# Unread matmuls in TensorE's waits between the last residual add and the first expert pair, two ring slots released with half of the projection

## The chip, the cores and the metric

The kernel runs on one core of one Trainium2 chip. The metric is the device time of one execution, in microseconds.

## What is computed

The trunk of a decoder with two layers, 512 tokens of 1024 features, all in f32. Each layer is a mixer (layer 0: gated MLP and forgetting attention, layer 1: sliding-window attention and a convolution), an output projection added to the residual `h`, a mixture of experts, and an embedding that is gated and added. What the change touches:

```
h = h + mix
m = rmsnorm(h, norm_ffn[i]).reshape(B * S, D)
h = h + hierarchical_moe(m, ...)          # top 1 of 4 groups, then top 2 of its 8 experts
gate = jax.nn.sigmoid(rmsnorm(h, ple_norm[i]) @ ple_w_gate[i])
h = h + gate * (p[i] @ ple_w_proj[i])
```

An expert is `silu(x @ w_gate) * (x @ w_up) @ w_down` with 256 hidden features; its three weights are 1 MB each, so a layer's experts are 96 MB.

## The kernel before

Tokens are worked in four row tiles of 128 (`t` 0 to 3). Each engine has its own program, written out by hand and ordered by semaphores.

**Weights.** All large weights pass through a ring of 12 slots of 1 MB (`ring`), filled in a fixed order by SyncE. Load n waits until its slot is free, which `released(n - 12)` names: the slots of the output projection (`out0`, `out1`, four items, two for each half of the columns) by `proj_done` 8, that is after all eight pieces of it. Item k of a layer's experts (`moe`) comes six to a pair of experts: two gates, two ups, two downs. Of pair 2 the first three items don't go through the ring but into three areas that are free then (`extra`, in the tiles work and aT), by `extra_sp` after the first twelve loads: it waits for the turn of all four row tiles (`turned`), for the store of all four (`x_stored`), and for the third for the logits. After that the loads of the ring go on, and each waits for the experts' matmuls (`gates_done`, `gateup`, `down_hi`).

**From the last residual add to the first pair.** `out_last_pe` gives TensorE's order: turn of tile 0, projection of tile 3's left half, turns of tiles 1 and 2, logits of tiles 0 and 1, projection of tile 3's right half (L560), logits of tile 2 (L1283), turn of tile 3 (L542, which waits for VectorE's L483), logits of tile 3. A turn is eight transposes of 128x128 into PSUM, from which ScalarE (L441) and VectorE (L447) fill aT. `route_dve` chooses groups and experts from two tiles' logits at a time. `router_pe` turns the embedding (`embed_pe`, L1787), waits for `chosen` and sums ranks (L1293). VectorE makes selection matrices (L1419), `ids_pe` multiplies token numbers with them (L1433), and from these VectorE has row numbers. GpSimd gathers a pair's rows from x_rows in DRAM (L1476), where ScalarE has stored the normed tiles (L461). `turn_x_pe` turns the 128 gathered rows (L1462), VectorE scales them (L1548), and `pair_pe` multiplies with the gates and ups of two experts (L1513: 64 instructions, the first 32 of them for the gates) and then with the downs (L1539). Row numbers of the later pairs are made behind pair 0 and 1.

**After the experts.** GpSimd scatters a pair's results to y_rows (L1487). ScalarE waits for the last scatter, issues the loads of two tiles of them (L1761), and then copies the first four pieces of the embedding's projection (L1812) out of PSUM; TensorE has room for four and waits for these copies with the other four (`project_pe`, L1804). VectorE adds the results (L1773), ScalarE squares a tile and takes the root (L422, L424), and TensorE turns it and multiplies (`ple_pe`, L1826).

An f32 matmul shows as two instructions in the trace, a transpose as one.

Of the kernel before, what the change touches and what calls it, by code (L numbers as in the profile page):

```python
# [34 lines left out]
P = 128  # L35
# [37 lines left out]
def build(nc, a, out):  # L73
    with ExitStack() as ctx:
# [377 lines left out]
        def norm_act(act, chain, u):  # L452

            if u % 3 == 1:
                for t in (0, 1, 2):
                    square_act(act, chain, u, t)
                for t in range(NT):
                    if t == NT - 1:
                        square_act(act, chain, u, t)
                    act.wait_ge(xn_ready, NT * u + t + 1)  # L460
                    act.dma_start(x_rows[P * t:P * (t + 1), :], xn[:, t, :]).then_inc(x_stored, 16)  # L461
                    copy_aT_act(act, u, t)
                return
            for t in range(NT):
                square_act(act, chain, u, t)
                if u == 0 and t >= 1:
                    if t == 1:
                        cols_act(act, chain)
                    copy_aT_act(act, u, t - 1)
            for t in range(NT - 1 if u == 0 else 0, NT):  # L470
                copy_aT_act(act, u, t)
# [84 lines left out]
        def out_part_pe(pe, l, t, n, c0, c1):  # L556
# [6 lines left out]
            if c1 == KC:  # L563
                last.then_inc(proj_done, 1)

        def out_last_pe(pe, l):

            u = 3 * l + 1
            turn_pe(pe, u, 0)
            pe.wait_ge(h_ready, 3 * NT * l + (2, 1)[l])  # L570
            out_part_pe(pe, l, 3, 0, 0, KC)
            turn_pe(pe, u, 1)
            turn_pe(pe, u, 2)
            logits_pe(pe, l, 0)
            logits_pe(pe, l, 1)
            out_part_pe(pe, l, 3, 1, 0, KC)
            logits_pe(pe, l, 2)
            turn_pe(pe, u, 3)
            logits_pe(pe, l, 3)

        def out_pe(pe):
# [651 lines left out]
        chosen, ranked = sem("chosen"), sem("ranked")  # L1233
        most_ready = sem("most_ready")
        pos_ready = sem("pos_ready")
        x_stored = sem("x_stored")
        sel_ready, placed, ids_ready = sem("sel_ready"), sem("placed"), sem("ids_ready")
        xg_loaded = [sem("xg_loaded0"), sem("xg_loaded1")]
        xg_lo, xg_turned = sem("xg_lo"), sem("xg_turned")
# [46 lines left out]

        def router_pe(pe, l):
            embed_pe(pe, l)

            pe.wait_ge(chosen, 2 * (l + 1))  # L1290
            for t in range(NT + 1):
                for s in range(min(t + 1, NT)):
                    last = pe.matmul(PS[:, 5, 32 * t:32 * (t + 1)], (upper if s == t else ones_b)[:, :],  # L1293
                                     both_b[:, s, :], start=(s == 0), stop=(s == min(t, NT - 1)))
            last.then_inc(ranked, 1)
# [194 lines left out]
                bounds_check=2 * SEQ - 1, oob_is_err=False).then_inc(y_stored[q], 16)  # L1490

        def pairs_pool(pool, l):
            pool.wait_ge(x_stored, 16 * NT * (l + 1))
            for g in range(3):
                x_load_pool(pool, l, g)
            for g in range(PAIRS):
                if g + 3 < PAIRS:
                    x_load_pool(pool, l, g + 3)
                y_store_pool(pool, l, g)
# [118 lines left out]

            eng.wait_ge(cold[l]["stored"], 16 * UNITS_OVER)

        def extra_sp(sp, l):

            sp.wait_ge(turned, NT * (3 * l + 2))
            sp.wait_ge(x_stored, 16 * NT * (l + 1))
            for x, (src, c) in enumerate(extra_items[l]):
                if x == 2:
                    sp.wait_ge(logits_done, NT * (l + 1))
                sp.dma_start(extra[x].rearrange("p (c n) -> p c n", c=c), src).then_inc(extra_loaded, 16)

        def over_sp(sp, l):  # L1630
            s = cold[l]
# [225 lines left out]
        def released(n):  # L1857


            for l in range(DEPTH):  # L1860
                k = n - first[f"out{l}"]
                if 0 <= k < 4:
                    return proj_done, 8 * (l + 1)
                k = n - first[f"pproj{l}"]
                if 0 <= k < 5:
                    return (gate_done if k else emb_done), 8 * (l + 1)
                k = n - first[f"moe{l}"]
                if 0 <= k < RING_ITEMS:
                    if k < 12:
                        return expert_released(l, k // 6, k % 6)  # L1870
                    k += len(extra)
                    return expert_released(l, k // 6, k % 6)
            k = n - first["even_in"]
            if 0 <= k < 10:
                return z_done, NT * (k // 2 + 1)
            k = n - first["odd_q"]
            return (z1_done, NT) if k < 2 else (z1_done, 2 * NT) if k < 3 else (c_done, 4) if k < 5 else (c_done, 8)
# [50 lines left out]
        def _(sp):  # L1928
# [11 lines left out]
            for l in range(DEPTH):  # L1940
                m0 = first[f"moe{l}"]
                while n < m0 + SLOTS:
                    if n == SLOTS:
                        pads_sp(sp)
                    if l == 1 and n == first["odd_a"] + SLOTS:
                        shift_sp(sp, 0)
                        shift_sp(sp, 1)
                    if l == 1 and n == first["out1"] + SLOTS:
                        shift_sp(sp, 2)
                        shift_sp(sp, 3)  # L1950
                    load(n)
                    n += 1
                extra_sp(sp, l)
                while n < m0 + 27:
                    load(n)
                    n += 1
                with sp.Fori(2, STEPS - 1) as it:
                    for x in range(SLOTS):
                        k = x % 6
                        w, c = (("moe_w_gate", KC), ("moe_w_up", KC), ("moe_w_down", 2))[k // 2]  # L1960
                        e = bass.ds(4 * it + 2 + 2 * (x // 6) + k % 2, 1)

                        s_, v_ = expert_released(l, 2 * it - 1 + x // 6, k)
                        sp.wait_ge(s_, v_)
                        sp.dma_start(slot(m0 + 3 + x, c), a[w][l, e].rearrange("e (p c) f -> p (e c) f", p=P)
                                     ).then_inc(slot_loaded[(m0 + 3 + x) % SLOTS], 16)
                n = m0 + 3 + SLOTS * (STEPS - 1)
                while n < m0 + RING_ITEMS:
                    load(n)
                    n += 1  # L1970
                over_sp(sp, l)
                while n < first[f"pgate{l}"] + 4:
                    load(n)
                    n += 1

                sp.wait_ge(rows_loaded_y[1], 32 * (l + 1))
# [6 lines left out]
        def _(act):  # L1983
# [3 lines left out]
            for l in range(DEPTH):  # L1987
# [15 lines left out]
                u = 3 * l + 2  # L2003
                for t in range(2):
                    y_load_act(act, l, t)
                project_act(act, l, range(0, 4))
                square_act(act, chain, u, 0)
                project_act(act, l, range(4, 8))
# [54 lines left out]
        def _(pe):  # L2063
            pe.wait_ge(const_ready, 1)
            for l in range(DEPTH):
                (even_pe, odd_pe)[l](pe)
                router_pe(pe, l)
                ids_pe(pe, l, 0)
                ids_pe(pe, l, 1)
                for b in range(2):  # L2070
                    turn_x_pe(pe, l, 0, 0, b)
                pair_pe(pe, l, 0, 0, True, (2, 3))
# [97 lines left out]
```

## Time and profile before

| | us |
|---|---|
| three runs | 1236.36, 1240.10, 1240.57; median 1240.1 |
| profiled execution | 1239.04 |
| its span | 1237.3 (1.7 less) |
| TensorE busy in the span | 1090.4 (88%) |
| DMA engines | 280.47 MB, mean 227 GB/s |
| mean granted clock | 0.964 of 2.4 GHz |

The views differ in what they tell. The page gives shares of the whole span. The chain of waits follows back from the last instruction what released what. The timeline gives each instruction with the idle time before it, and the windows give the granted TensorE clock of a stretch: 1.00 is 2.4 GHz, 0.50 is 1.2 GHz.

### The profile page before, as it was taken

To read this page: it belongs to the slowest core of one execution; us is meant where nothing else is said; L and a number is where in the kernel's file an instruction comes from. 1 tells how busy PE (TensorE), PEld (TensorE's weight loads), DVE (VectorE), ACT (ScalarE), POOL (GpSimd) and SP (SyncE) were. 2 spreads that over 40 slices of the span, in tenths; PEclk is the share of its full clock that TensorE was granted. 3 is DMA by queue.
4 is the path that set the end of the run, shared out by engine and by line. 5 is a ranking of instruction groups with operands and counts; after the bars stand their busy time and mean duration, and the time that the engine had idled before them with its cause. 6 is when DMAs were issued, how large, how long until landed. Compare 5 with 4: busy or idle time off the path is not lost.

```text
span 1237.3 us, 13994 instructions
## 1 busy us (share of the span) xinstructions
PE 1090.4 (88%) x5486; PEld 587.7 (47%) x5486; DVE 361.5 (29%) x788; ACT 226.7 (18%) x520; POOL 129.5 (10%) x153
## 2 busy tenths in 40 slices
PE   6999989998599878878998999999869988877798
PEld 3434457645355444443444644344635544444343
DVE  1023337513442111111432313332354221111241
ACT  3111033212100000001433122332210000000230
POOL 9210030000121111100000000100012110110000
PEclk9999999998699999998999999999869998999999
DMA  9921110003699999996813221700469999999611
GB/s 296 285 86 68 69 68 1 1 17 142 255 411 410 421 420 420 420 416 249 285 55 136 102 84 37 193 1 17 157 275 393 415 424 421 421 419 417 258 51 51
DMA packets 66072, 280.47 MB, mean 227 GB/s; under 512 B 11192, under 2 KB 14504, under 8 KB 40424
## 3 DMA queue, kind: packets, MB, share of 16 engines
q1 hardware_dynamic: 51320, 247.80, 51.2%
q0 software_dynamic: 10304, 17.86, 4.0%
q10 hardware_dynamic: 4400, 14.16, 3.1%
q8 instruction: 31, 0.51, 0.2%
q14 instruction: 17, 0.14, 0.0%
HBM read 272.37 MB, written 24.18 MB: 240 GB/s over the span
## 4 chain that ended last, share of the span: by engine, by line
PE 65%; DMA 25%; DVE 4%; ACT 3%; issue 2%; SPq 0%; ACTq 0%; POOLq 0%; DVEq 0%
DMA ring<-in_moe_w_up_dram 22%; PE psum_banks L650 11%; PE psum_banks L1513 10%; PE psum_banks L560 9%; PE psum_banks L1826 9%; PE psum_banks L882 5%; PE psum_banks L1539 4%; PE psum_banks L874 3%; PE psum_banks L893 2%; PE psum_banks L542 2%; PE psum_banks L324 1%; PE psum_banks L1283 1%; DMA aT<-x_rows,x_row 1%; DMA y_rows<-work,y_row 1%; PE psum_banks L349 1%
## 5 line engine op out<-in xcount | busy, mean ns | idle before, releaser
L1513 PE MATMUL psum_banks<-ring,work 128*64 128x256 f32 x1952 | 234.1, 392 | 53.4 <-DMA ring<-in_moe_w_up_dram 36.1
L1513 PEld LDWEIGHTS psum_banks<-ring,work 128*64 128x64 f32 x1952 | 157.0, 141 | 137.5 <-issue 77.7
L650 PE MATMUL psum_banks<-ring,aT 128*128 128x512 f32 x320 | 140.0, 598 | 1.6 <-ACT aT L441 1.6
L1539 PE MATMUL psum_banks<-ring,work 128*64 128x512 f32 x512 | 116.9, 598 | 6.2 <-DMA ring<-in_moe_w_down_dram 3.0
L560 PE MATMUL psum_banks<-ring,work 128*128 128x512 f32 x256 | 114.6, 607 | 1.5 <-ACT work L1084 0.8
L1826 PE MATMUL psum_banks<-ring,aT 128*128 128x512 f32 x256 | 111.3, 593 | 2.9 <-ACT aT L441 2.9
L650 PEld LDWEIGHTS psum_banks<-ring,aT 128*128 128x128 f32 x320 | 61.0, 192 | 78.1 <-issue 78.1
L1476 POOL DMA_INDIRECT aT<-x_rows,x_row x32 | 32.9, 1027 | 497.8 <-DVE y_row L1451 279.7
L1556 DVE TENSOR_TENSOR work<-work,psum_banks 128x256 f32<-128x256 f32 x32 | 13.5, 421 | 241.5 <-ACT work L1575 241.3
L560 PEld LDWEIGHTS psum_banks<-ring,work 128*128 128x128 f32 x256 | 49.4, 195 | 62.5 <-issue 61.6
L1826 PEld LDWEIGHTS psum_banks<-ring,aT 128*128 128x128 f32 x256 | 48.0, 190 | 60.7 <-issue 60.7
L1575 ACT ACTIVATE work<-psum_banks 128x256 f32<-128x256 f32 x32 | 12.3, 384 | 335.2 <-PE psum_banks L1513 335.2
L1539 PEld LDWEIGHTS psum_banks<-ring,work 128*64 128x64 f32 x512 | 35.9, 136 | 66.4 <-issue 53.1
L882 PE MATMUL psum_banks<-aT,ring 128*128 128x512 f32 x128 | 57.3, 605 | 0.0
L1487 POOL DMA_INDIRECT y_rows<-work,y_row x32 | 34.5, 1079 | 183.2 <-DVE work L1568 183.2
L1462 PE MATMUL psum_banks<-ident,aT 128*128 128x128 f32 x256 | 41.5, 289 | 13.1 <-DMA aT<-x_rows,x_row 13.1
L1568 DVE COPY work<-psum_banks 128x512 f32<-128x512 f32 x32 | 22.1, 692 | 104.0 <-PE psum_banks L1539 104.0
L1548 DVE TENSOR_TENSOR work<-psum_banks,gffn 128x512 f32<-128x512 f32 x64 | 44.0, 688 | 12.9 <-PE psum_banks L1462 12.5
L874 PE MATMUL psum_banks<-ring,aT 128*128 128x512 f32 (+1 forms) x128 | 43.5, 500 | 4.0 <-ACT aT L441 4.0
L422 ACT ACTIVATE work<-h_res 128x1024 f32<-128x1024 f32 x24 | 25.4, 1056 | 105.7 <-DVE h_res L598 84.2
L1579 ACT ACTIVATE work<-psum_banks 128x512 f32<-128x512 f32 x32 | 19.1, 597 | 124.1 <-PE psum_banks L1539 124.1
L1462 PEld LDWEIGHTS psum_banks<-ident,aT 128*128 128x128 f32 x256 | 30.1, 147 | 23.3 <-DMA aT<-x_rows,x_row 13.3
(280 smaller groups left out, 1053.3 us busy)
## 6 DMA issues: line engine op xcount, KB each, us to landing
ring<-in_moe_w_down_dram SPq DMA_DIRECT2D x64, 1024.0 KB, 24.6
ring<-in_moe_w_up_dram SPq DMA_DIRECT2D x62, 1024.0 KB, 24.4
ring<-in_moe_w_gate_dram SPq DMA_DIRECT2D x60, 1024.0 KB, 25.5
ring<-in_even_w_in_dram SPq DMA_DIRECT2D x10, 1024.0 KB, 20.1
ring<-in_ple_w_gate_dram SPq DMA_DIRECT2D x8, 1024.0 KB, 22.9
work<-y_rows ACTq DMA_DIRECT2D x8, 1024.0 KB, 4.7
ring<-in_odd_w_in_dram SPq DMA_DIRECT2D x7, 1024.0 KB, 11.8
ring<-in_even_w_out_dram SPq DMA_DIRECT2D x4, 1024.0 KB, 12.9
```

What stands on the lines that cost most here:

```text
L422: chain.link(nc.scalar.activation(junk[:, 0:D], h[:, t, :], ACT.Square, accum_out=ss[:, k:k + 1]))
L560: last = pe.matmul(PS[:, OUT_BANK[l][t] + n, :], yT[l][:, c, P * t:P * (t + 1)], slot(n0 + 2 * n + c // 4, 4)[:, c % 4, :], start=(c == 0) ...
L650: last = pe.matmul(PS[:, m % 4, :], aT[:, c, P * t:P * (t + 1)], slot(n0 + 2 * b + c // 4, 4)[:, c % 4, :], start=(c == 0), stop=(c == KC ...
L874: last = pe.matmul(PS[:, 4 * b + t, 0:w], aT[:, c, P * t:P * (t + 1)], rhs, start=(c == 0), stop=(c == KC - 1))
L882: last = pe.matmul(PS[:, bank, :], slot(n0 + c // 4, 4)[:, c % 4, P * j:P * (j + 1)], aT[:, c, :], start=(c == 0), stop=(c == KC - 1))
L1462: last = pe.transpose(PS[:, 2 + b, P * c:P * (c + 1)], xg[:, q, P * (4 * b + c):P * (4 * b + c + 1)], ident[:, :])
L1476: nc.gpsimd.indirect_dma_start(out=xg[:, q, :], out_offset=None, in_=x_rows, in_offset=bass.IndirectOffsetOnAxis(ap=x_row[:, g:g + 1], axi ...
L1487: nc.gpsimd.indirect_dma_start(out=y_rows, out_offset=bass.IndirectOffsetOnAxis(ap=y_row[:, g:g + 1], axis=0), in_=ysb[:, q, :], in_offset ...
L1513: last = pe.matmul(PS[CAP * e:CAP * (e + 1), 4, FE * part:FE * (part + 1)], xT[:, q, c, CAP * e:CAP * (e + 1)], weights(l, it, q, 2 * part ...
L1539: last = pe.matmul(PS[CAP * e:CAP * (e + 1), 6 + n, :], hidT[:, q, f, CAP * e:CAP * (e + 1)], weights(l, it, q, 4 + e)[:, f, HALF * n:HALF ...
L1548: nc.vector.tensor_tensor(xT[:, q, 4 * b:4 * (b + 1), :], PS[:, 2 + b, :].rearrange("p (c s) -> p c s", c=4), gffn[:, l, 4 * b:4 * (b + 1) ...
L1826: last = pe.matmul(PS[:, m % 4, :], aT[:, c, P * t:P * (t + 1)], slot(ng + 2 * n + c // 4, 4)[:, c % 4, :], start=(c == 0), stop=(c == KC ...
```

## The change

`keep_busy_pe` multiplies ident with mean_w into columns 384 to 511 of a PSUM bank, n times; nothing reads them. It waits for nothing. It is put ahead of the turn of tile 3 (7), ahead of its logits (4), ahead of the ranks (10), ahead of the first (3) and second (4) row-number matmuls, and ahead of the turn of the first gathered rows (16), in both layers.

Of the four slots of the output projection the first two are released by `proj_done` 7 instead of 8. `x_stored` becomes two semaphores, for tiles 0 and 1 and for tiles 2 and 3. The first extra area is loaded ahead of the ring's last two loads, as soon as tiles 0 and 1 are turned and stored; then come the third and the second.

ScalarE gets a Sqrt of one column, unread, between the loads of the experts' results and the first copies of the embedding's projection.

```diff
+        def keep_busy_pe(pe, bank, n):
+            for _ in range(n):
+                pe.matmul(PS[:, bank, 384:512], ident[:, :], mean_w[:, :], start=True, stop=True)
...
             logits_pe(pe, l, 2)
+            keep_busy_pe(pe, (4, 0)[l], 7)
             turn_pe(pe, u, 3)
+            keep_busy_pe(pe, (4, 0)[l], 4)
             logits_pe(pe, l, 3)
...
             embed_pe(pe, l)
+            keep_busy_pe(pe, 4, 10)
...
-            pool.wait_ge(x_stored, 16 * NT * (l + 1))
+            for b in range(2):
+                pool.wait_ge(x_stored[b], 16 * 2 * (l + 1))
...
-        def extra_sp(sp, l):
-            sp.wait_ge(turned, NT * (3 * l + 2))
-            sp.wait_ge(x_stored, 16 * NT * (l + 1))
-            for x, (src, c) in enumerate(extra_items[l]):
-                if x == 2:
-                    sp.wait_ge(logits_done, NT * (l + 1))
-                sp.dma_start(extra[x].rearrange("p (c n) -> p c n", c=c), src).then_inc(extra_loaded, 16)
+        def extra_sp(sp, l, x):
+            if x < 2:
+                sp.wait_ge(turned, NT * (3 * l + 1) + 2 * (x + 1))
+                sp.wait_ge(x_stored[x], 16 * 2 * (l + 1))
+            else:
+                sp.wait_ge(logits_done, NT * (l + 1))
+            src, c = extra_items[l][x]
+            sp.dma_start(extra[x].rearrange("p (c n) -> p c n", c=c), src).then_inc(extra_loaded, 16)
...
-                    return proj_done, 8 * (l + 1)
+                    return proj_done, 8 * l + (7 if k < 2 else 8)
...
                 while n < m0 + SLOTS:
+                    if n == m0 + SLOTS - 2:
+                        extra_sp(sp, l, 0)
...
-                extra_sp(sp, l)
+                extra_sp(sp, l, 2)
+                extra_sp(sp, l, 1)
...
                     y_load_act(act, l, t)
+                nc.scalar.activation(nmax[:, 0:1], eps[:, :], ACT.Sqrt)
                 project_act(act, l, range(0, 4))
...
                 router_pe(pe, l)
+                keep_busy_pe(pe, 4, 3)
                 ids_pe(pe, l, 0)
+                keep_busy_pe(pe, 4, 4)
                 ids_pe(pe, l, 1)
+                keep_busy_pe(pe, 4, 16)
```

## Rows read from the trace of the kernel before

**Rows 1.** The page, the span in 40 slices of 30.9 us: DMA rate
```profile
GB/s 296 285 86 68 69 68 1 1 17 142 255 411 410 421 420 420 420 416 249 285 55 136 102 84 37 193 1 17 157 275 393 415 424 421 421 419 417 258 51 51
```

**Rows 2.** Timeline, end of both expert stages: start us, us, what, [idle before and its releaser]
```profile
559.45 3.67 PE L1513 MATMUL psum_banks<-ring,work 128*64 128x256 f32 x32 [1.27 <-DMA ring<-in_moe_w_up_dram]
...
1142.78 3.67 PE L1513 MATMUL psum_banks<-ring,work 128*64 128x256 f32 x32 [1.31 <-DMA ring<-in_moe_w_up_dram]
```

**Rows 3.** Timeline, SyncE's issues: start us, us, engine, line, what; both layers
```profile
333.64 0.33 SPq L1937 DMA_DIRECT2D ring<-in_moe_w_up_dram  x1
...
918.02 0.33 SPq L1937 DMA_DIRECT2D ring<-in_moe_w_up_dram  x1
```

**Rows 4.** DMA rate from 295 to 345 us, 40 slices of 1.25 us
```profile
GB/s 0 0 0 0 0 105 413 433 419 347 357 419 410 439 419 243 413 419 406 426 419 410 292 59 3 0 0 0 0 0 0 85 249 419 433 433 413 426 436 410
```

**Rows 5.** Chain that ended last, layer 0, 276 to 345 us
```profile
313.13 0.23 DVE work L1332
...
316.74 7.79 DMA aT<-x_rows,x_row
...
324.58 1.98 PE psum_banks L1462 x8
...
327.32 9.72 PE psum_banks L1513 x64
```

**Rows 6.** Timeline, layer 0, columns as in rows 3, [idle before and its releaser]
```profile
300.43 1.87 PE L1283 MATMUL psum_banks<-wr,aT 128*128 128x36 f32 x16
...
300.62 0.80 SPq L1937 DMA_DIRECT2D ring<-in_moe_w_up_dram  x2
...
304.26 1.09 PE L542 MATMUL psum_banks<-ident,work 128*128 128x128 f32 x8 [1.96 <-DVE work L483]
...
306.58 3.63 PE L1283 MATMUL psum_banks<-wr,aT 128*128 128x36 f32 x16 [1.23 <-ACT aT L441]
...
310.02 1.95 PE L1787 MATMUL psum_banks<-ident,work 128*128 128x128 f32 x8
...
312.73 0.80 SPq L1628 DMA_DIRECT2D work<-in_moe_w_gate_dram  x2
...
315.14 0.27 PE L1433 MATMUL psum_banks<-token,work 128*128 128x4 bf16 x4 [1.18 <-DVE work L1419]
```

**Rows 7.** Chain that ended last, layer 1, gather and pair 0
```profile
903.24 6.37 DMA aT<-x_rows,x_row
...
912.40 9.03 PE psum_banks L1513 x64
```

**Rows 8.** Windows: us, busy (x) of PE, PEld, DVE, ACT, POOL, PEclk, DMA share, GB/s
```profile
290.00:292.00 2.00, 2.00 (x19) 2.00 (x18) 0.00 (x0) 0.00 (x0) 0.00 (x0) 0.91 0.00 0
...
304.00:306.00 2.00, 1.09 (x8) 0.86 (x8) 0.81 (x2) 0.61 (x3) 0.00 (x0) 0.83 1.02 430
...
332.00:334.00 2.00, 2.00 (x18) 1.28 (x16) 0.00 (x0) 0.00 (x0) 0.00 (x0) 0.85 0.00 0
```

**Rows 9.** Timeline and window of 32 transposes, end of layer 0's mixer
```profile
233.16 3.66 PE L697 MATMUL psum_banks<-ident,work 128*128 128x128 f32 x32
...
236.00:238.00 2.00, 1.31 (x9) 0.88 (x8) 0.97 (x3) 1.18 (x2) 0.00 (x0) 1.00 0.00 0
```

**Rows 10.** Source line L1476 (gather of a pair's rows), 32 of them
```profile
DMA to landing us min/median/max: 5.2/8.2/9.4
```

**Rows 11.** Timeline, tail of the layers, layer 0 then layer 1
```profile
578.38 2.07 ACT L1812 ACTIVATE work<-psum_banks 128x512 f32<-128x512 f32 x4 [10.69 <-DMA y_rows<-work,y_row]
...
579.03 10.18 PE L1804 MATMUL psum_banks<-ring,work 128*128 128x512 f32 x16 [3.20 <-ACT work L1812]
...
586.12 1.28 ACT L424 ACT_TABLE_LOAD   x1
...
1162.22 8.73 PE L1804 MATMUL psum_banks<-ring,work 128*128 128x512 f32 x16 [3.06 <-ACT work L1812]
...
1171.83 1.10 PE L542 MATMUL psum_banks<-ident,work 128*128 128x128 f32 x8 [0.88 <-DVE work L486]
```

More of the change, by code:

```diff
@@ L460, in norm_act @@
                     act.wait_ge(xn_ready, NT * u + t + 1)
-                    act.dma_start(x_rows[P * t:P * (t + 1), :], xn[:, t, :]).then_inc(x_stored, 16)
+                    act.dma_start(x_rows[P * t:P * (t + 1), :], xn[:, t, :]).then_inc(x_stored[t // 2], 16)
                     copy_aT_act(act, u, t)
@@ L1235, in build @@
         pos_ready = sem("pos_ready")
-        x_stored = sem("x_stored")
+        x_stored = [sem("x_stored0"), sem("x_stored1")]
         sel_ready, placed, ids_ready = sem("sel_ready"), sem("placed"), sem("ids_ready")
```

## The prediction, made before the changed kernel was run

> **What bounds the kernel now.** I read the page's 40 slices first [rows 1]: two long stretches of eight slices or so stand at some 420 GB/s, the most that this trace shows. These are the two expert stages. The timeline [rows 2] says the same: late in both stages TensorE waits for weight loads, for the last time ahead of the matmuls at 559.45 and 1142.78. So inside an expert stage the transfers bound, and a faster TensorE there is worth nothing.
>
> The DMA queue stood empty shortly before that, though. SyncE's issues [rows 3] show how the stream starts: ring slots are full, and the next weights can only be asked for when the first pair has finished its gate matmuls, at 333.64 in layer 0 and 918.02 in layer 1. The DMA rates from 295 to 345 us [rows 4], 1.25 us a figure, show next to nothing for some 9 us ahead of that. From the start of the stream to the last wait it is 559.45 - 333.64 = 225.8 us in layer 0 and 1142.78 - 918.02 = 224.8 us in layer 1 [rows 2, 3]: the same length twice, whatever came before. So the question is **how early the first pair's gate half ends**, and the end moves one for one with it.
>
> What leads up to it is a chain [rows 5, 6]: last residual add, normed row tile, turn (304.26), logits of tile 3 (306.58, 3.63 us), routing on VectorE (310.2 to 313.36), ranks, row numbers (from 315.14), the gather of the first pair's rows (316.74, 7.79 us), turn (324.58, 1.98 us), pair 0 (327.32, 64 instructions in 9.72 us). In layer 1 [rows 7] the gather takes 6.37 and pair 0 9.03.
>
> The granted clock [rows 8] is 1.2 GHz in all of this from about 305.3 (0.83 in 304 to 306, 0.50 after) to 332.6 (0.85 in 332 to 334), after TensorE had stood idle but for eight transposes since 302.3 (the idle of 1.96 ahead of them is in [rows 6]).
>
> **The change, part by part.** Sums are made against the profiled execution (1239.04 us, span 1237.3), which is 1.1 below the median of the three runs, 1240.1.
>
> *Length of a filler.* No filler is in this trace. An ordinary f32 matmul is two instructions here (eight matmuls of a logit tile are x16). At full clock 8 transposes of 128 columns take 1.09 and 16 logit instructions 1.87 us [rows 6], so 0.107 (less the tail) to 0.117 each; a filler is 0.21 to 0.23 us. At 1.2 GHz 16 logit instructions take 3.63 and 8 transposes 1.95 [rows 6]: 0.43 to 0.45 a filler. I take 0.23 and 0.45.
>
> *Do they fit.* At 2.4 GHz: seven (1.6) from 302.3 to 303.9, the turn starts at 304.26; four (0.9) from 305.35 to 306.3, logits at 306.58; three (0.7) in the wait of 1.18 ahead of the first row-number matmuls [rows 6]; four (0.9) ahead of the second, which the first gather doesn't need; sixteen (3.7) in the gather's wait, from the last row-number matmuls (two of VectorE's steps behind the first, near 317.3 and 903.9) to the landing at 324.5 and 909.6: 7.2 and 5.7 us, which become 4.6 and 4.5 by the gather's gain below. The ten (2.3) are the tight ones: with logits ending at 308.4 and eight transposes to 309.4 they end at 311.7, and the routing, 3.15 us after the logits, is ready at 311.65. Cost 0 to 0.1. At 1.2 GHz the ten take 4.5 and hold the ranks back; that is a rival.
>
> *What the clock gives.* Logits of tile 3: 3.63 to 1.87, -1.75 per layer. Turn of the first pair: 8 transposes from 1.98 to 1.09, but VectorE copies each half (0.69) behind it, so -0.6. Gate half of pair 0: layer 0 from 327.32 to 333.64 is 6.3; at full clock the 32 instructions of a half take 3.67 [rows 2], so -2.6; layer 1 from 912.40 to 918.02 is 5.6, -1.9.
>
> Does the clock hold through it? Rows for and against: seven fillers fill 1.6 of the idle 1.96 that stands ahead of the fall. But at 290 to 292, in back-to-back logits that show as fully busy, it fell (0.91) [rows 8]; being busy in the trace is no guarantee. The nearest thing to a filler is a transpose, of the same tile, and 32 of these at 233.16 stood at 1.00 [rows 9]. There remain logits of tile 3, the small ranks and row-number matmuls, and a rest of the gather's wait, where it can still fall. One fall costs about half of a stretch like those of [rows 11] (3.3 to 6.8 us at 1.2 GHz): 1.7 to 3.4. I put 0.6 in for a fall now and then over both layers, none in the likeliest case, and up to 3.4 a layer in the range.
>
> The Trainium skill (TensorE: Matmul & The Clock Gate, Part 4, on transposes) says that transposes do not count as busy for the gate. The 32 transposes of rows 9, with the projection behind them at 1.00, speak against that here. By the rule the turn and the token transposes would leave holes between the fillers, and the sum would be rival B's.
>
> *Two slots and one extra given back early.* Before, four slots wait for the whole projection (first issue at 300.62), and three extra slots for the store of the last row tile (312.73) [rows 6]; that is 7 MB of backlog, at over 400 GB/s until 323 [rows 4], and the first gather lands as it ends. After, two slots are asked for at about 286.7 and one extra at 288, where the DMA engines have nothing, so 3 MB (7.5 us at 420 GB/s) leave the backlog. The gather then has its engines nearly free. The shortest landing of a gather is 5.2 [rows 10]; against 7.79 and 6.37 that is -2.6 and -1.2. Bounds: nothing, and 4.0 (my estimate of a quite free landing: 5.2 less about half of the 2.5 that 1 MB takes at 420 GB/s), which is -3.8 and -2.4. I take 5.2, the same kind of transfer. On SyncE's queue two loads of pair 1 stand behind the new waits, needed only 20 us later. On GpSimd the wait for two semaphores instead of one is satisfied long before the row numbers. As the ring is full before pair 0 in any case, earlier loads by themselves start no stream earlier.
>
> *The Sqrt ahead of the embedding copies.* It pulls the table load (1.28) off the path to the normed tile (586.12 in layer 0) [rows 11]. But ScalarE waits for the last scatter ahead of it, so load and Sqrt (1.28 + 0.29) come just before the first copy (578.38), on which TensorE waits for the second half of the projection (579.03, 1162.22). That starts 1.57 later, at 580.6 and 1163.8, after a longer idle. Sixteen instructions are 6.8 at full clock plus 1.6 to 3.2 for the cold start (before, by 10.18 and 8.73 with a tail of 0.2 each: 3.2 in layer 0, 1.7 in layer 1). Layer 0: the turn follows the projection's end at 589.2 directly, so +1.57 and up to -1.6 by luck of the clock: 0 to 1.6, I take +0.9. Layer 1: there was 0.88 of slack ahead of the turn at 1171.83; +0.7 to +2.3, I take +1.6. Were the load hidden in the scatter's wait, the two together would give 0 to -0.9. Sum +2.5.
>
> **Sum.** Layer 0: -1.75 - 2.6 - 0.6 - 2.6 = -7.55. Layer 1: -1.75 - 1.2 - 0.6 - 1.9 = -5.45. Both -13.0, tail +2.5, ten fillers and a fall +0.7: -9.8, and 1239.0 - 9.8 = 1229.2, rounded 1229. That is the forecast, chance 0.50.
>
> **Rivals.**
> - *A, slower:* the clock falls before the ten fillers and they run at 1.2 GHz. Embedding transposes then end at 312.0, the ten at 316.5 against the 313.41 of now: +3.1; three, four and sixteen (7.2) end near 328.0 against 324.58. Layer 0 +3.4, layer 1 (sixteen from 907.4 to 914.6 against 909.65) +4.9, tail +2.5, nothing gained: 1239.0 + 10.8 = 1250. It decides when fillers at 1.2 GHz outlast VectorE's 3.15 us. Against it: dense work raised the clock within 6.8 us in every row. If only the ten suffer, 1238 to 1243. Chance 0.07.
> - *B, half of the clock's gain:* it falls after the row-number matmuls or in the rest of the gather's wait, and pair 0 starts at 1.2 GHz as now. Then -4.95 and -3.55, tail +2.5: 1233. Speaks for it: the gather's wait ends in an idle of 1 us, turn and copies follow. Chance 0.25.
> - *C, the gather is no shorter* (its time is its own, not the backlog's): -13.0 + 3.8 + 3.2 = -6.0, 1233. For it: the median landing is 8.2 [rows 10]. Chance 0.10.
> - *D, the stream does not move with its start:* everything gained is waited for at the next weights, and the tail costs 2.5: 1241.5. Against it the two lengths 225.8 and 224.8. It is also the case in which the change does nothing of what it says. Chance 0.08.
>
> The range takes in B and C, the bounds of gather and tail below, and a fall of the clock in each layer above: 1222 to 1240. A measurement of this kernel tells about 0.5% (6 us) from no change, so faster is below 1234: forecast, most of B and C, 0.77; same 0.17 (part of B and C, half of D, the mild end of A); slower 0.06 (A).
>
> **What would show it.** Clock 1.00 from 302 to the second pair in both layers; logits of tile 3 in 1.9; the gather's landing at 5 to 5.5; first stream issue at 326 (333.64 now) and still 225 us from there to the last wait; in the tail, table load before the first embedding copy, projection half starting 1.6 later behind it. Wrong if the ranks matmuls start over 0.5 us after VectorE is done, if pair 0's 64 instructions take over 9 us, or if the stretch from stream start to last wait grows.

## The result, and the profile after

The changed kernel takes 1222.9 us (median of 4, 1221.4 to 1226.1) against 1239.8 of the kernel before beside it; ratio 0.988, 95% interval 0.986 to 0.990. It is faster by 16.9 us, where 11 were forecast against the median; 1222.9 lies near the lower end of the forecast's range, 1222 to 1240. Its profiled execution took 1226.05 (span 1224.3), 13.0 less than that of before; the forecast for that difference was 9.8.

The page's DMA rates in 40 slices, of after; it answers to [rows 1]:

```profile
GB/s 294 293 86 69 69 69 1 1 17 213 265 391 417 421 420 420 419 413 224 300 44 137 103 83 40 195 1 18 228 263 396 421 421 421 421 420 412 233 53 52
```

The high stretches are no shorter: seven slices in each layer stand above 390 GB/s, as before. The tenth slice and the twenty-ninth, two ahead of the high stretches, hold more bytes than before (213 for 142, 228 for 157): the weights asked for early.

Timeline of after, layer 0 and then layer 1, columns as in [rows 3], [idle before and its releaser]; L569 is the fillers:

```profile
299.77 1.87 PE L1290 MATMUL psum_banks<-wr,aT 128*128 128x36 f32 x16
...
305.94 1.97 PE L1290 MATMUL psum_banks<-wr,aT 128*128 128x36 f32 x16 [0.34 <-ACT aT L441]
...
308.65 2.40 PE L569 MATMUL psum_banks<-mean_w,ident 128*128 128x128 f32 x20
...
314.76 3.82 PE L569 MATMUL psum_banks<-mean_w,ident 128*128 128x128 f32 x32
318.86 1.09 PE L1470 MATMUL psum_banks<-ident,aT 128*128 128x128 f32 x8 [0.28 <-DMA aT<-x_rows,x_row]
320.90 7.13 PE L1522 MATMUL psum_banks<-ring,work 128*64 128x256 f32 x64 [0.94 <-DVE work L1557]
...
324.61 0.33 SPq L1947 DMA_DIRECT2D ring<-in_moe_w_up_dram  x1
...
550.99 3.67 PE L1522 MATMUL psum_banks<-ring,work 128*64 128x256 f32 x32 [1.28 <-DMA ring<-in_moe_w_up_dram]
...
879.60 1.87 PE L1290 MATMUL psum_banks<-wr,aT 128*128 128x36 f32 x16
...
894.59 3.82 PE L569 MATMUL psum_banks<-mean_w,ident 128*128 128x128 f32 x32
898.24 1.04 PE L1470 MATMUL psum_banks<-ident,aT 128*128 128x128 f32 x8
900.22 7.13 PE L1522 MATMUL psum_banks<-ring,work 128*64 128x256 f32 x64 [0.94 <-DVE work L1557]
...
903.93 0.33 SPq L1947 DMA_DIRECT2D ring<-in_moe_w_up_dram  x1
...
1128.65 3.67 PE L1522 MATMUL psum_banks<-ring,work 128*64 128x256 f32 x32 [1.31 <-DMA ring<-in_moe_w_up_dram]
```

For layer 1 of the kernel before, the same timeline has these starts of the logits of tiles 2 and 3 and of the turn of the gathered rows:

```profile
887.02 1.87 PE L1283 MATMUL psum_banks<-wr,aT 128*128 128x36 f32 x16
...
893.17 3.63 PE L1283 MATMUL psum_banks<-wr,aT 128*128 128x36 f32 x16 [1.23 <-ACT aT L441]
...
909.65 1.97 PE L1462 MATMUL psum_banks<-ident,aT 128*128 128x128 f32 x8 [5.79 <-DMA aT<-x_rows,x_row]
```

In after the logits of tile 3 take 1.97 (3.63 in [rows 6]), the turn of the gathered rows 1.09, pair 0 7.13 (9.72 in [rows 5], 9.03 in [rows 7]). From 298 to 332 and from 878 to 912 the granted clock is 1.00, that is 2.4 GHz. Two of the windows of 2 us (busy of PE, PEld, DVE, ACT, POOL, then the clock, DMA share, GB/s):

```profile
304.00:306.00 2.00, 1.66 (x16) 1.47 (x14) 0.69 (x1) 1.15 (x4) 0.00 (x0) 1.00 1.05 360
...
320.00:322.00 2.00, 1.10 (x10) 0.77 (x12) 2.00 (x3) 0.00 (x0) 0.00 (x0) 1.00 0.05 18
```

The first stood at 0.83 in [rows 8]. The chain that ended last, layer 0, has the gather (7.79 in [rows 5]):

```profile
314.40 4.42 DMA aT<-x_rows,x_row
```

To compare kernels I cut each profile at the same events (us, layer 0 / layer 1). "Stream" is from SyncE's first issue in pair 0 to the last wait for weights:

| stretch | before | after | change |
|---|---|---|---|
| logits of tile 2 to logits of tile 3 | 6.15 / 6.15 | 6.17 / 6.16 | 0 |
| to the gather's start | 10.16 / 10.07 | 8.46 / 8.38 | -1.70 / -1.69 |
| to the turn of its rows | 7.84 / 6.41 | 4.46 / 4.10 | -3.38 / -2.31 |
| to pair 0 | 2.74 / 2.75 | 2.04 / 1.98 | -0.70 / -0.77 |
| to the stream's start | 6.32 / 5.62 | 3.71 / 3.71 | -2.61 / -1.91 |
| stream | 225.8 / 224.8 | 226.4 / 224.7 | +0.6 / 0 |
| to the first load of results | 18.06 / 17.93 | 17.69 / 17.74 | -0.4 / -0.2 |
| to the gated projection | 14.01 / 13.64 | 15.40 / 14.97 | +1.4 / +1.3 |

Ahead of layer 0's rows the profiles differ by -0.7, between the layers and behind them by nothing. Sum, stretch by stretch: -0.7 - 8.4 + 0.6 - 0.4 + 1.4 - 6.7 - 0.2 + 1.3 = -13.1, against 13.0 between the spans.

### The profile page after: what moved, and what is told of

Its sections match the earlier page's. It is cut to its first block, busy times and chain, and to the rows that moved or that the text cites. A ratio compares the mean times of both kernels' runs of the same rounds, so it can differ in the third digit from the quotient of the medians.

```text
span 1224.3 us, 14350 instructions
## 1 busy us (share of the span) xinstructions
PE 1102.6 (90%) x5662; PEld 600.8 (49%) x5662; DVE 361.8 (30%) x788; ACT 227.6 (19%) x522; POOL 129.3 (11%) x153
## 4 chain that ended last, share of the span: by engine, by line
PE 67%; DMA 24%; DVE 4%; ACT 2%; issue 2%; POOL 1%; SPq 0%; ACTq 0%; POOLq 0%; DVEq 0%
DMA ring<-in_moe_w_up_dram 22%; PE psum_banks L657 11%; PE psum_banks L1522 10%; PE psum_banks L560 9%; PE psum_banks L1836 9%; PE psum_banks L889 5%; PE psum_banks L1548 4%; PE psum_banks L881 4%; PE psum_banks L900 2%; PE psum_banks L542 2%; PE psum_banks L1814 2%; PE psum_banks L324 1%; DMA y_rows<-work,y_row 1%; PE psum_banks L349 1%; PE psum_banks L1290 1%
## 5 line engine op out<-in xcount | busy, mean ns | idle before, releaser
L1522 PE MATMUL psum_banks<-ring,work 128*64 128x256 f32 x1952 | 231.0, 389 | 52.2 <-DMA ring<-in_moe_w_up_dram 35.8
L560 PE MATMUL psum_banks<-ring,work 128*128 128x512 f32 x256 | 114.7, 608 | 1.5 <-ACT work L1091 0.8
L1565 DVE TENSOR_TENSOR work<-work,psum_banks 128x256 f32<-128x256 f32 x32 | 13.5, 421 | 241.1 <-ACT work L1584 241.0
L1814 PE MATMUL psum_banks<-ring,work 128*128 128x512 f32 x64 | 34.2, 697 | 8.5 <-ACT work L1822 8.5
## 6 DMA issues: line engine op xcount, KB each, us to landing
ring<-in_moe_w_down_dram SPq DMA_DIRECT2D x64, 1024.0 KB, 24.3
```

The source lines that it names most:

```text
L560: last = pe.matmul(PS[:, OUT_BANK[l][t] + n, :], yT[l][:, c, P * t:P * (t + 1)], slot(n0 + 2 * n + c // 4, 4)[:, c % 4, :], start=(c == 0) ...
L1522: last = pe.matmul(PS[CAP * e:CAP * (e + 1), 4, FE * part:FE * (part + 1)], xT[:, q, c, CAP * e:CAP * (e + 1)], weights(l, it, q, 2 * part ...
L1814: last = pe.matmul(PS[:, m % 4, :], pT[:, k, P * t:P * (t + 1)], slot(np_, 2)[:, k, HALF * n:HALF * (n + 1)], start=(k == 0), stop=(k == 1))
```

## The experiments

My theory: the clock and the gather each shorten one stretch of the chain, the terms add up, and the Sqrt costs 2.5. Rivals: the two parts need each other; the early loads alone do the work; the stream takes something back. Each edit is given against the changed kernel unless it says otherwise. No kernel here changes what is computed; fillers and Sqrt are read by nothing.

**The pair again.** The changed kernel, a second time ("second run", "second profile" below).

> The changed kernel once more, to see how much single executions differ and to have its time beside the others. Its first profile (1226.05 us) lies 3 us over its median (1222.92). Theory 1 (the start of the expert stream sets the end): time 1221 to 1225; first stream issue of both layers within 0.5 us of where the first profile has it, counted from the end of the projection (24.6 in layer 0, 24.3 in layer 1); what differs between executions lies elsewhere. Rival (the stream itself got shorter than in the kernel before): from stream start to the last wait under 224 us in this profile, where it was 226.4 and 224.7 in the first profile and 225.8 and 224.8 before.

Measured: 1223.3 (median of 6), ratio 0.9865 [0.984, 0.989]. Its streams start 24.8 / 24.4 us after the logits of tile 2, as in the first profile. They last 227.6 / 226.3, so the rival of a shorter stream is out, and the stream is not always as long as before. The kernel before itself, in a later run:

> The kernel before once more, for a second profile of it. Theory 2 (a fall of the clock in pair 0 to 2 leaves holes in the stream; before, the clock rises within pair 0's gate half and no fall follows): from the end of the projection to the stream start 33 us in layer 0 and 31 to 33 in layer 1, clock 1.00 for 60 us after it, streams of 225.7 and 224.8 us. Time 1238 to 1240. Rival (falls behind the stream start come as often here): streams of 227 us as in half of the changed kernels.

Measured: 1238.9 (median of 12), ratio 1.0004 [0.999, 1.002]. Its streams last 225.9 / 224.7, with the clock at 1.00 for 60 us behind their start, as expected. So the gain is 16 us; the 13.0 of the profiles is the low end, as after's profiled execution was the slowest of its four. One source of such spread is seen in a stretch that the change doesn't touch: from the gated projection of layer 0 to layer 1's logits of tile 2 the profiles read 292.3, 294.0, 295.5 to 295.7 or 296.3, with 1, 2, 3 and 4 falls of the clock in them. Both profiles of before and that of after had 3; the second profile of after had 1.

**Part one alone: the early loads, without the fillers.** The Sqrt stays in.

```diff
-            keep_busy_pe(pe, (4, 0)[l], 7)
...
-            keep_busy_pe(pe, (4, 0)[l], 4)
...
-            keep_busy_pe(pe, 4, 10)
...
-                keep_busy_pe(pe, 4, 3)
...
-                keep_busy_pe(pe, 4, 4)
...
-                keep_busy_pe(pe, 4, 16)
```

> The changed kernel with all fillers taken out: early slots, early extra and Sqrt stay. Theory 1: what is left is the shorter gather, 3.4 us in layer 0 and 2.3 in layer 1, less 2.7 of the Sqrt: 3.0 faster than before, about 1237. Gather landing 4.4 us after its start, clock 1.2 GHz from the turn of tile 3 to pair 0, stream start at 24.6 + 5.0 = 29.6 after the projection's end. Rival (the early loads carry the whole gain, the fillers nothing): 1223 to 1226.

Measured: 1233.2, ratio 0.9946 [0.993, 0.997]. Timeline, layer 0:

```profile
320.76 1.97 PE L1467 MATMUL psum_banks<-ident,aT 128*128 128x128 f32 x8 [3.89 <-DMA aT<-x_rows,x_row]
323.51 10.00 PE L1519 MATMUL psum_banks<-ring,work 128*64 128x256 f32 x64 [0.78 <-DVE work L1554]
...
330.10 0.33 SPq L1944 DMA_DIRECT2D ring<-in_moe_w_up_dram  x1
```

The gather lands as soon as in after (4.36 in the chain, 3.56 in layer 1). The turn runs at 1.2 GHz, and so does the larger part of pair 0. Early loads with the Sqrt are worth 6.0, where 3.0 were expected. The streams start 30.1 / 28.0 us after the logits of tile 2 (33.2 / 31.0 before), 6.1 earlier in all, close to the 5.7 that the expectation had for the gather. What did not show is its 2.7 for the Sqrt: the tail reads 14.03 / 14.73 in this profile against 14.01 / 13.64 before.

**Part two alone: the kernel before, with the six calls of keep_busy_pe.**

```diff
+            keep_busy_pe(pe, (4, 0)[l], 7)
...
+            keep_busy_pe(pe, (4, 0)[l], 4)
...
+            keep_busy_pe(pe, 4, 10)
...
+                keep_busy_pe(pe, 4, 3)
...
+                keep_busy_pe(pe, 4, 4)
...
+                keep_busy_pe(pe, 4, 16)
```

> The kernel before with the fillers alone, at the same six places. Theory 1 with the two parts additive: logits 1.7, turn 0.7, gate half 2.6 and 1.9 us in the two layers: 9.3 faster, 1230.5. Theory 1 with the gather bound by the backlog (it lands when the queue ahead of it is through, at about 324 whatever the row numbers): the 2.3 us won ahead of the gather are given back in it, its landing takes 10 us instead of 7.8, and only 3.3 and 2.6 remain: 5.9 faster, 1234, with the clock perhaps falling again in the longer wait. Rival (the fillers carry the whole gain): 1223 to 1226.

Measured: 1238.2, ratio 0.9989 [0.997, 1.001]: 1.1 faster, which can't be told from nothing, and less than both theories expected. Timeline and then one window, layer 0:

```profile
311.44 3.82 PE L569 MATMUL psum_banks<-mean_w,ident 128*128 128x128 f32 x32
...
320.56 1.97 PE L1470 MATMUL psum_banks<-ident,aT 128*128 128x128 f32 x8 [5.30 <-DMA aT<-x_rows,x_row]
323.31 9.35 PE L1521 MATMUL psum_banks<-ring,work 128*64 128x256 f32 x64 [0.78 <-DVE work L1556]
...
329.25 0.33 SPq L1945 DMA_DIRECT2D ring<-in_moe_w_up_dram  x1
```

```profile
318.00:320.00 2.00, 0.00 (x0) 0.00 (x0) 0.00 (x0) 0.00 (x0) 0.00 (x0) 0.50 0.97 399
```

The gather starts 1.7 earlier in the chain and lands no earlier: it takes 9.47, since the backlog's end, not its own start, sets its landing (24.1 us from logits of tile 2 to the turn, in this kernel and in before; in layer 1 23.2, with 22.6 and 23.1 in the two profiles of before). The sixteen fillers are done at 315.3, TensorE stands idle for 5.3 us, and ahead of the turn the clock is 0.50: the turn and most of pair 0 are back at 1.2 GHz. So the parts don't add up: 1.1 (fillers) and 6.0 (early loads and Sqrt) alone, 16 together.

**Without the sixteen alone.**

```diff
-                keep_busy_pe(pe, 4, 16)
```

> The changed kernel without the sixteen fillers in the wait for the first gather. Theory 1 (they hold the clock for pair 0): after the row-number matmuls TensorE idles some 3.9 us, the clock falls, the first turn to pair 0 is 2.75 again (2.0), the gate half 5.4 to 6.6 (3.7); stream start 2.4 to 3.6 later in each layer, 1223.3 + 4.8 to 7.2 = 1228 to 1230.5. Rival (sixteen only fill time, and delay the turn in layer 1, where they end after the gather has landed): same as the changed kernel or up to 1 us faster.

Measured: 1225.1, ratio 0.989 [0.986, 0.991]. Timeline, layer 0:

```profile
317.62 1.97 PE L1470 MATMUL psum_banks<-ident,aT 128*128 128x128 f32 x8 [3.63 <-DMA aT<-x_rows,x_row]
320.38 8.63 PE L1522 MATMUL psum_banks<-ring,work 128*64 128x256 f32 x64 [0.78 <-DVE work L1557]
...
325.60 0.33 SPq L1947 DMA_DIRECT2D ring<-in_moe_w_up_dram  x1
```

The stream starts 26.7 us after logits 2 in place of 24.8, in layer 1 26.8 in place of 24.3, yet the time is under the expectation of 1228 to 1230.5: 2 lost against the runs of after, where the two later starts add up to 4.4. Its streams are the shortest of all (225.3 / 224.6).

**Twenty for the ten ahead of the ranks.**

```diff
-            keep_busy_pe(pe, 4, 10)
+            keep_busy_pe(pe, 4, 20)
```

> The changed kernel with twenty fillers instead of ten ahead of the ranks matmuls. Theory 1 (ten is just what VectorE's routing covers, and any more stands on the path of the stream): ten more at 0.23 us are 2.3 us in each layer, to be seen from logits of tile 3 to the gather (8.46 becomes 10.8), 1223.3 + 4.6 = 1228. Rival (the ranks have slack, or the stream absorbs a later start): within 1 us of 1223.3.

Measured: 1222.3, ratio 0.988 [0.986, 0.990], a miss. The local cost is there: 40 instructions in 4.63 us hold the ranks back by 2.0, and the stream starts 26.5 / 26.4 us after logits 2, 1.7 / 2.0 later than in the second run of after. But nothing of it is seen in the medians. The next table shows what takes most of it up.

**What the stream gives back.** DMA rate and clock in 5 us windows from the stream's start, layer 0, first of the changed kernel (second run), then of the kernel with twenty:

```profile
329.03:334.03 5.00, 3.91 (x14) 1.71 (x16) 2.65 (x8) 0.00 (x0) 1.98 (x2) 0.68 1.00 423
334.03:339.03 5.00, 5.00 (x38) 2.48 (x36) 2.68 (x2) 0.60 (x1) 1.09 (x1) 0.98 0.87 329
339.03:344.03 5.00, 5.00 (x67) 3.33 (x64) 1.61 (x5) 0.38 (x1) 1.11 (x1) 1.00 0.97 315
```

```profile
330.56:335.56 5.00, 3.83 (x20) 1.76 (x22) 2.65 (x8) 0.60 (x1) 1.98 (x2) 1.00 1.01 425
335.56:340.56 5.00, 5.00 (x46) 3.09 (x44) 4.02 (x3) 0.00 (x0) 2.19 (x1) 1.00 1.02 392
340.56:345.56 5.00, 3.85 (x54) 2.50 (x50) 1.54 (x11) 0.39 (x1) 0.00 (x0) 1.00 1.00 380
```

In the first, the clock falls once behind pair 0 (0.68), and the rate shows a hole (329 and 315 for 392 and 380). My reading is that the matmuls get to their ends later and so give their slots back later. The downs of pair 0, in the same two profiles, take 1.5 us longer under the fall:

```profile
331.14 5.16 PE L1548 MATMUL psum_banks<-ring,work 128*64 128x512 f32 x16
```

```profile
332.67 3.65 PE L1548 MATMUL psum_banks<-ring,work 128*64 128x512 f32 x16
```

Over the 28 stages of 14 profiles, by whether the clock fell within 30 us of the stream's start:

| stream, us | no fall | with a fall |
|---|---|---|
| layer 0 | 225.3 to 226.1 (9) | 226.4 to 227.6 (5) |
| layer 1 | 224.6 to 225.0 (9) | 226.2 to 228.1 (5) |

The ranges don't overlap; stages with a fall are 1.4 and 2.2 longer on average. There was one in 8 of 10 stages of the changed kernel (profiled twice) and of the three kernels with a changed tail alone, in one of two without any fillers and one of two with fillers alone, in none of the two with twenty, none of the two without the sixteen, none of the six of the three remaining kernels (late extra, late slots, fillers in the pairs), and none of the four of before. The whole from logits 2 to the last wait is therefore 252.4 / 250.6 in after's second profile and 252.3 / 251.2 with twenty. Against after's first profile (251.2 / 249.1) twenty is 1.1 / 2.1 longer, so the later start isn't free where no fall comes. I can't say from these runs why the clock falls there in one and not in the other.

**Only half of the early loads.** First the extra areas late again, behind the ring's twelve and with the waits of before, the slots early:

```diff
             if x < 2:
-                sp.wait_ge(turned, NT * (3 * l + 1) + 2 * (x + 1))
-                sp.wait_ge(x_stored[x], 16 * 2 * (l + 1))
+                sp.wait_ge(turned, NT * (3 * l + 2))
+                for b in range(2):
+                    sp.wait_ge(x_stored[b], 16 * 2 * (l + 1))
...
-                    if n == m0 + SLOTS - 2:
-                        extra_sp(sp, l, 0)
...
-                extra_sp(sp, l, 2)
-                extra_sp(sp, l, 1)
+                for x in range(3):
+                    extra_sp(sp, l, x)
```

> The changed kernel with all three extra areas loaded after the twelfth ring load and on the waits of before; the two slots stay early. Theory 1 (the gather lands when the backlog is through): from 300 us the queue holds 2 MB, the last store and then 3 MB from about 307.5, 7.5 us: free at 315.5 or so, a gather started at 14.5 us after the projection's end lands 0.5 to 1 us later (5 to 5.4 instead of 4.4). Time within 1.5 us of the changed kernel, 1224 to 1225. Rival (each MB in the backlog costs its 2.5 us): 1228.

Measured: 1229.4, ratio 0.992 [0.991, 0.994]: 6 us lost, not up to 1.5, and more than the rival's 1228. Then the slots late, the extras early:

```diff
-                    return proj_done, 8 * l + (7 if k < 2 else 8)
+                    return proj_done, 8 * (l + 1)
```

> The changed kernel with all four slots of the output projection released by its end; the split extra waits stay. Theory 1: now 4 MB and an extra stand ahead of the last store, and two extras behind it, so the queue is through near 319 and the gather lands 2.5 to 3 us later (7 instead of 4.4), TensorE idles after the sixteen fillers and the clock may fall too: 1228.5 to 1232. Rival (the extra carried the gain, the slots don't matter): 1223 to 1224.5.

Measured: 1236.8, ratio 0.998 [0.997, 0.999]: 13.5 lost, and above the 1228.5 to 1232 expected; the profiled execution took 1233.6, within 2 of it. Timelines of layer 0, first of the late extra, then of the late slots:

```profile
320.40 1.61 PE L1470 MATMUL psum_banks<-ident,aT 128*128 128x128 f32 x8 [1.94 <-DMA aT<-x_rows,x_row]
322.80 9.50 PE L1522 MATMUL psum_banks<-ring,work 128*64 128x256 f32 x64 [0.78 <-DVE work L1557]
...
328.89 0.33 SPq L1948 DMA_DIRECT2D ring<-in_moe_w_up_dram  x1
```

```profile
322.53 1.97 PE L1470 MATMUL psum_banks<-ident,aT 128*128 128x128 f32 x8 [3.91 <-DMA aT<-x_rows,x_row]
325.29 9.02 PE L1522 MATMUL psum_banks<-ring,work 128*64 128x256 f32 x64 [0.78 <-DVE work L1557]
...
330.89 0.33 SPq L1947 DMA_DIRECT2D ring<-in_moe_w_up_dram  x1
```

The sixteen cover 3.8 us. A gather of 6.1 leaves 1.94 of idle, one of 8.1 leaves 3.91, and in both pair 0 starts at 1.2 GHz. With the late extra the landing costs 1.7 us and the stream starts 4.4 later than in after's profile (29.25 for 24.84 after logits 2), with the late slots 3.6 and 6.2: the lost clock costs 2.7 and 2.6 beside the late landing, about the same for the short miss as for the long one. In layer 1 the turn starts 1.4 and 4.1 later and the stream 3.0 and 6.3, so there it costs 1.5 and 2.3. One MB more in the backlog lengthens the landing by 1.7 / 2.0 (late extra), two by 3.6 / 4.6 (late slots), against 2.5 for 1 MB at 420 GB/s: the rival of the first of these runs had the size nearly right, and both the extra and the slots carry part of the gain.

**The Sqrt.** Its line removed:

```diff
-                nc.scalar.activation(nmax[:, 0:1], eps[:, :], ACT.Sqrt)
```

> The changed kernel without the unread Sqrt ahead of the embedding copies. Theory 1 (the Sqrt costs, as it stands on TensorE's path): 1.4 us faster in layer 0 and 1.3 in layer 1, so 2.7 faster than the changed kernel, about 1220. In the profile the table load is back at the root (L424), the second half of the projection starts 1.5 earlier after the scatter's landing. Rival (the table load off the path pays): 1.3 to 2.6 slower than the changed kernel, 1224 to 1226.

Measured: 1224.4, ratio 0.988 [0.985, 0.991], a miss: no gain. Timeline of layer 0, first after, then without it:

```profile
569.53 1.28 ACT L2019 ACT_TABLE_LOAD   x1 [10.34 <-DMA y_rows<-work,y_row]
...
571.57 10.20 PE L1814 MATMUL psum_banks<-ring,work 128*128 128x512 f32 x16 [4.23 <-ACT work L1822]
...
581.61 1.04 PE L542 MATMUL psum_banks<-ident,work 128*128 128x128 f32 x8
```

```profile
568.81 7.13 PE L1814 MATMUL psum_banks<-ring,work 128*128 128x512 f32 x16 [2.73 <-ACT work L1822]
...
575.91 1.28 ACT L424 ACT_TABLE_LOAD   x1
...
578.54 1.09 PE L542 MATMUL psum_banks<-ident,work 128*128 128x128 f32 x8 [2.60 <-DVE work L486]
```

As the prediction had it, the load moves from behind the projection to ahead of it, and the second half starts 2.89 us after the first load's issue in place of 1.52. From that issue to the gated projection it is 13.8 / 14.0 without the Sqrt; with it layer 0 shows 14.0 mostly and 15.4 in after's first profile, layer 1 mostly 14.7 to 15.2. (The exceptions are 14.8 in layer 0 with the late extra and 12.8 in layer 1 with twenty.) So it costs nothing to 1.4 in layer 0 and about 1.0 in layer 1. That is near what a measurement of six runs tells, and both streams had a fall here (227.4 / 228.1), so the median doesn't settle it.

Sqrt ahead of the loads of results, where ScalarE has nothing else:

```diff
+                nc.scalar.activation(nmax[:, 0:1], eps[:, :], ACT.Sqrt)
                 for t in range(2):
                     y_load_act(act, l, t)
-                nc.scalar.activation(nmax[:, 0:1], eps[:, :], ACT.Sqrt)
```

> The changed kernel with the Sqrt one step earlier, ahead of ScalarE's wait for the last scatter. Theory 1: the table load and the Sqrt fall into an idle of 10 us, copies start right behind the issues of the result loads (1.52 us from there to the projection's second half, not 2.89) and the root has its table. From these issues to the first matmul of the gated projection about 13.7 us in both layers (14.0 to 15.4 in the two profiles of the changed kernel): 1.0 to 1.5 us a layer, 1220.5 to 1221.5. Rival (the table is loaded anew behind the wait, or the time is set by the clock alone): 1223.3.

Measured: 1222.2, ratio 0.986 [0.984, 0.989]: lower than the changed kernel by less than its runs can tell, and above the 1220.5 to 1221.5 expected. The stretch from the loads of results to the gated projection is 12.4 / 14.1, where 13.7 was expected in both layers; both streams had a fall (227.0 / 227.8). Then, on top, thirteen fillers in the wait between the projection's halves:

```diff
+                if m == 4:
+                    keep_busy_pe(pe, 4, 13)
```

> As the early Sqrt, and thirteen fillers between the fourth and the fifth piece of the embedding's projection, where TensorE idles some 3 us and restarts at 1.2 GHz. Theory 1 (the projection's end holds the turn up by the cold start): the second half takes 7.1 instead of 8.7 to 10.2 us, the normed tile becomes the later one, and the stretch from the issues of the result loads to the gated projection falls to 12.7: 1.3 to 2.7 us a layer below the changed kernel, 1218 to 1219. Rival (fillers outlast the wait and the copies are late): 1223 or more.

Measured: 1222.1, ratio 0.987 [0.984, 0.989], 3 above the expectation. Timeline, layer 0, and a window behind the projection in layer 1:

```profile
566.37 3.06 PE L569 MATMUL psum_banks<-mean_w,ident 128*128 128x128 f32 x26
569.39 7.13 PE L1816 MATMUL psum_banks<-ring,work 128*128 128x512 f32 x16
```

```profile
1155.00:1157.00 2.00, 1.38 (x2) 0.84 (x3) 1.97 (x2) 0.37 (x2) 0.00 (x0) 0.56 0.45 188
```

The tail does what it should: the half takes 7.13 at full clock in both layers (10.20 in after's layer 0; with the early Sqrt alone 7.13 in layer 0 and 10.19 in layer 1), and the stretch from the loads of results to the gated projection is 12.6 in both layers (15.4 and 15.0 in after). In layer 1 the clock then falls right behind it (0.56), and the stretch from there to the end is 64.4 for 62.9. Last, on top of this, five fillers in pair 0 and in pair 1 of each layer, ahead of the wait for the hidden values, against the hole in the stream (`y_lo` says that their PSUM bank is free):

```diff
+            if ids:
+                if g >= 1:
+                    pe.wait_ge(y_lo, g)
+                keep_busy_pe(pe, 6, 5)
             pe.wait_ge(hid_ready, g + 1)
```

> The kernel with the early Sqrt and the thirteen fillers in the tail, and five more fillers in the first and the second pair of each layer, behind the row-number matmuls, where TensorE waits 1.3 to 1.5 us for VectorE. Theory 2 (a clock fall there makes the hole in the stream, 1.4 to 2 us each): stream start as now, no fall within 60 us of it, streams of 225.7 and 224.8 us in both layers, 1220 to 1221. Rival (the length of the stream is the memory's and has nothing to do with the clock): streams of 225 to 228 as before, 1222.

Measured: 1222.3, ratio 0.986 [0.984, 0.987]. Both streams are without a fall (225.7 / 224.6), as expected; two stages are few for that, as the kernel without these five had one stage without a fall, too. The time is above the 1220 to 1221 expected. In layer 1 a fall comes again in the tail, which ends 66.0 after the gated projection's start:

```profile
1157.00:1159.00 2.00, 2.00 (x4) 0.68 (x3) 0.43 (x2) 1.44 (x3) 0.00 (x0) 0.50 0.00 0
```

These three versions, and that with twenty, have medians 0.6 to 1.2 below the changed kernel's two; their intervals overlap its own, so none is shown to beat it.

## Why the prediction was right, and where it was off

- **The bound** held in the main: the stream's length stayed within 0.6 of before in the first profile, and the end moved with its start. In the second it grew by 1.8 / 1.5, which the prediction had named as a sign of being wrong. Rival D fell as a whole, but a piece of it is real: stages with a fall of the clock near their start are 1.4 and 2.2 longer, and 8 of 10 stages of this kernel and its variants in the tail had one. The prediction had no such term (its 0.6 for a fall was meant ahead of the stream); it took the length as a constant from two stages that both had no fall.
- **The clock's terms** were right in size: logits -1.75 against -1.70, turn -0.6 against -0.70 / -0.77, gate half -2.6 / -1.9 against -2.61 / -1.91. Rivals A and B didn't come. A filler is 0.24 (32 instructions in 3.82), 0.23 was taken.
- **The ten fillers** fit as computed: they end at 311.05 and the ranks start at 311.09 without an idle. Twenty hold them back by 2.0.
- **The gather** is the term that was mis-sized: -2.6 / -1.2 from the shortest landing in the trace, 5.2; it was -3.4 / -2.3. With 3 MB less in the backlog the landing is 4.1 to 4.4 in layer 0 and 3.2 to 4.1 in layer 1. The 5.2 of [rows 10] was itself behind a rest of the backlog (the gather that starts at 905.03, while the rate stays above 300 GB/s until 908.7), and I should have gone to the bound of 4.0, or below. In layer 1 the sixteen then outlast it (landed by 897.6, turn at 898.24), so 0.6 of this is lost.
- **The Sqrt**: forecast +0.9 / +1.6 in the tail, seen +1.4 / +1.3 in the first profile, and 0 to 1.4 / about 1.0 over the others. Mechanism right; the median of the kernel without it shows no gain.
- **The sum.** Against the forecast -9.8 the gather gave 1.9 more and the clock 0.2 more, the tail took 0.2 more, and of the allowance of 0.7 the stream took 0.5: -11.8. The other 1.2 of the 13.0 lie ahead of layer 0's logits (0.7) and between the last weights and the loads of results (0.6). I didn't trace them; both stretches differ by as much or more between kernels that are the same there (the first from 296.5 to 300.4, the second from 17.5 to 18.3), so they are luck as far as is known. The medians differ by 3 more than the profiles; the falls in stretches that the change doesn't touch differ by that much from one execution to the next, but I have no profile of those runs.
- **What the prediction had wrong in its view**, though it didn't change its number: it took the parts as additive, each with a price of its own. Rival C priced a gather that is no shorter at 1233. The kernel with late slots, where that is so, takes 1236.8, and the one with fillers alone 1238.2, as a late landing also outlasts the sixteen and drops the clock for pair 0. The right total hung on the shorter landing coming as well.
- The Trainium skill (TensorE: Matmul & The Clock Gate, Part 4, on transposes) has it that transposes don't count as busy for the gate in the way that matmuls do. After's traces agree with [rows 9] against it: the turn of tile 3 and the embedding's transposes, eight each (1.1 us) between fillers or logits, stand in windows at 1.00 (above, 304 to 306), and rival B, which the rule would give, stayed away.

## What to carry to other kernels

Price a cover together with the wait that it covers. Fillers alone were worth next to nothing (1.1 here): the landing did not move with the gather's start, and they ended before it. Where a wait outlasted its fillers by 1.3 to 3.9 us, the clock cost 1.5 to 2.7 on top of the late landing, in layer 0 as much for the short miss as for the long one. Before a transfer's best case is taken from a trace, look at whether its engines were free at that time. A gain of clock at one place should be followed into the next places where TensorE waits, since a fall there can give back 1.4 to 2.2.

## What the runs showed of the hardware

- One short fall of the clock costs dense work about 1.65 us: the stretch between the layers read 292.3 with one, 294.0 with two and 295.5 to 295.7 with three (296.3 with four, only 0.7 more). Where a fall was filled away at one place, it was in two of four stages seen right behind it: with the tail's thirteen fillers layer 1 had none in the projection and one in the piece behind that, 1155 to 1159; layer 0 had none there. That the one brings the other is not shown.
- The first gather of 128 rows of 4 KB lands in 3.2 to 4.4 us where the early loads have shortened the backlog, in 6.1 / 5.5 with the extra area late, in 8.1 with the two slots late, and in 9.5 / 8.6 where it started 1.7 earlier on the whole backlog.
- An f32 multiply with 128 columns is two instructions of 0.12 to 0.13 us each in rows of them (14 in 1.81, 32 in 3.82, 40 in 4.63).
- The table load takes 1.28 and the activation behind it shows 0.20, but the next one starts 0.11 behind its start: load and unread Sqrt cost 1.37 where 1.57 was reckoned.
